# First layer of a hybrid decoder trunk: the next group's norm ahead of each unit's work, h taken block by block, weight requests placed anew

**Trace summary.** The page is one execution under the profiler, slowest core; times in us unless marked ns, Lnnn a source line. Parts: engine busy times, 40 slices in busy tenths (PEclk is TensorE's granted clock), DMA queues, the critical chain, the costliest instruction groups (busy, mean ns, idle before and its releaser), DMA issues.

```text
span 3662.6 us, 54485 instructions; the slowest of 8 cores (3650.4 to 3662.6 us)
## 1 busy us (share of the span) xinstructions
PE 3363.4 (92%) x18920; PEld 1628.6 (44%) x18920; DVE 1492.7 (41%) x2411; ACT 1801.8 (49%) x2783; POOL 780.5 (21%) x947
## 2 busy tenths in 40 slices
PE   3779889999989988999999858999998998899999
PEld 1445434444444433444445423444445554344444
DVE  2546534221456535211155457211246774431222
ACT  3657556224547555244436743443247885554322
POOL 2558501000022101000010032010017883100000
PEclk8989999999999999999999979999999999999999
DMA  6132222442320013343235402343312222133233
GB/s 138 18 41 30 30 31 33 52 56 37 47 30 13 13 18 41 47 58 40 36 45 119 111 12 29 53 58 41 39 24 32 30 30 30 24 41 40 36 41 104
DMA packets 259880, 160.03 MB, mean 44 GB/s; under 512 B 4768, under 2 KB 248736, under 8 KB 259616
## 3 DMA queue, kind: packets, MB, share of 16 engines
q0 software_dynamic: 225888, 116.24, 25.7%
q1 hardware_dynamic: 33728, 40.31, 3.5%
HBM read 255.98 MB, written 16.78 MB: 74 GB/s over the span
## 4 chain that ended last, share of the span: by engine, by line
PE 76%; DVE 8%; ACT 7%; issue 5%; DMA 2%; POOL 1%; DVEq 0%; ACTq 0%; POOLq 0%; SPq 0%
PE ps L429 73%; DVE hT L496 2%; DVE scr L1228 2%; ACT scr L1132 1%; ACT scr L1134 1%; ACT mixT L1122 1%; DVE xT L760 1%; PE ps L1403 1%; POOL scr L1312 1%; ACT scr L1126 1%; DVE mixT L692 1%; ACT scr L670 1%; ACT scr L673 1%; DMA wslot<-wup 1%; PE ps L1404 0%
## 5 line engine op out<-in xcount | busy, mean ns | idle before, releaser
L429 PE MATMUL ps<-hT,wslot 128*128 128x512 bf16 x6944 | 1568.1, 382 | 81.5 <-DVE mixT L692 37.3
L429 PE MATMUL ps<-mixT,wslot 128*128 128x512 bf16 (+1 forms) x4640 | 1071.7, 381 | 40.6 <-DVE xT L760 11.3
L429 PEld LDWEIGHTS ps<-hT,wslot 128*128 128x128 bf16 x6944 | 671.4, 98 | 884.6 <-issue 133.8
L820 DVE TENSOR_TENSOR xT<-ps,xT 128x512 f32<-128x512 f32 x512 | 351.7, 691 | 1191.7 <-PE ps L429 1191.7
L801 ACT ACTIVATE scr<-ps 128x512 f32<-128x512 f32 x512 | 304.8, 595 | 867.4 <-PE ps L429 865.9
L429 PEld LDWEIGHTS ps<-mixT,wslot 128*128 128x128 bf16 x4640 | 454.0, 98 | 597.0 <-issue 68.0
L429 PE MATMUL ps<-scr,wslot 128*128 128x512 bf16 (+1 forms) x1120 | 274.3, 370 | 0.0
L803 ACT ACTIVATE mixT<-scr 128x512 bf16<-128x512 f32 x384 | 241.7, 629 | 36.2 <-ACT scr L801 1.1
L416 POOL DMA_DIRECT2D wslot<-wdn x64 | 56.0, 874 | 734.9 <-PE ps L429 734.9
L416 POOL DMA_DIRECT2D wslot<-wup x64 | 56.2, 879 | 622.5 <-PE ps L429 622.5
L429 PE MATMUL ps<-scr,cstb 128*128 128x512 bf16 x462 | 144.5, 384 | 34.4 <-ACT scr L1503 9.5
(11 more groups left out here) (159 smaller groups left out, 3373.6 us busy)
## 6 DMA issues: line engine op xcount, KB each, us to landing
wslot<-wup POOLq DMA_DIRECT2D x64, 512.0 KB, 6.1
wslot<-wdn POOLq DMA_DIRECT2D x64, 512.0 KB, 6.1
wslot<-win POOLq DMA_DIRECT2D x53, 512.0 KB, 6.5
wslot<-wout POOLq DMA_DIRECT2D x24, 512.0 KB, 6.1
xT<-x SPq DMA_DIRECT2D x8, 1024.0 KB, 24.4
wslot<-wkv POOLq DMA_DIRECT2D x16, 512.0 KB, 6.4
y<-xT SPq DMA_DIRECT2D x6, 1024.0 KB, 4.2
ud<-scr SPq DMA_DIRECT2D x8, 512.0 KB, 6.8
```

What stands on the lines that cost most here:

```text
L429: ins = pe.e.matmul(out, a, b, start=i == 0, stop=i == len(pairs) - 1)
L820: dve.e.tensor_tensor(xT[:, o, gs(g)], ps[:, mlp_bank["dn", l, hp, o, g], :], xT[:, o, gs(g)], ALU.add).then_inc(*up("dnadd", (l, hp, o, g)))
```

**Timings so far.**

- time, median of 3 runs: 3663.76 us (3663.0 to 4234.9)
- profiled execution: 3664.24 us
- its span, slowest core: 3662.6 us (cores 3650.4 to 3662.6)
- TensorE busy: 3363.4 us, 92%
- ScalarE / VectorE / GpSimd busy: 49% / 41% / 21%
- chain that ended last: TensorE 76%, VectorE 8%, ScalarE 7%, issue 5%, DMA 2%, GpSimd 1%
- TensorE busy per 40th of the span (tenths), first eight: 3 7 7 9 8 8 9 9

**Task.**

```python
def rms_norm(x, g):
    y = xf * lax.rsqrt(jnp.mean(xf * xf, axis=-1, keepdims=True) + RMS_EPS)
    return y * g

for layer in range(DEPTH):            # SEQ 2048, D_MODEL 1024
    h = rms_norm(x, norm_mix_g[layer])
    memn = rms_norm(mem, mem_norm_g[layer])
    if kind == 0:
        proj = h @ a_w_in[idx]        # q, f, inp, gate: 8 heads of 128 each
        mix = hgrn2_mixer(...)        # f = lb + (1-lb) sigmoid; S = f S + k v^T; o = S^T q
                                      # per-head rms_norm(o) * silu(gate)
    xa = memory_cross_attention(proj[..., -512:], memn, xa_w_kv[layer], ...)
    x = x + concat([mix, xa]) @ w_out
    x = x + square(relu(rms_norm(x, norm_mlp_g[layer]) @ w_up)) @ w_down
```

**Modification.** In layer 0 the squares, Ln and Exp of group i+1's norm stand before unit i's own work on ScalarE, the squares also on GpSimd; TensorE's sum over ones stands between the two projections of unit i; VectorE's eight products are cut in four before unit i's work and four behind it. The sum over ones and the first projection of units 0 to 3 wait for each block as it is written, not for the last. GpSimd asks for one weight once the first half of x's first group has landed, and for the other four after the first squares; later requests are placed in other positions of its iteration. In the rows, L429 is the helper of all accumulated matmuls, L461 the squares, L496 the products that write h.

```diff
+    def proj_behind_norm(pe, b, wt, c0, l, w, g):
+
+        for kc in range(8):
+            pe.wait_ge(*at("nh", (l, w, g, kc)))
+            ins = pe.e.matmul(ps[:, b, :], wt[:, kc, c0:c0 + 128], hT[:, kc, gs(g)], start=kc == 0, stop=kc == 7)
+        return ins
...
     def nm_pe(pe, l, w, g, b):
         sq, _ = nm_bufs(w, g)
         pe.wait_ge(*hold(b, "nLn", (l, w, g)))
-        pe.wait_ge(*at("nsqP", (l, w, g, NPOOL[-1])))
-        pe.wait_ge(*at("nsqA", (l, w, g, 7)))
-        acc(pe, ps[:, b, :], [(onesb, sq[:, c, :]) for c in range(8)]).then_inc(*up("pe_nss", (l, w, g)))
+        for c in range(8):
+            pe.wait_ge(*at("nsqP" if c in NPOOL else "nsqA", (l, w, g, c)))
+            ins = pe.e.matmul(ps[:, b, :], onesb, sq[:, c, :], start=c == 0, stop=c == 7)
+        ins.then_inc(*up("pe_nss", (l, w, g)))
...
@@ hg_pe
-                if h == 0:
-                    pe.wait_ge(*h_ready(l, 0, g))
                 pe.wait_ge(*landed(W["fg", l][h]))
                 pe.wait_ge(*hold(BF_, "hE1", (l, i)))
-                proj(pe, BF_, wf, 0, g)
+                if h == 0:
+                    proj_behind_norm(pe, BF_, wf, 0, l, 0, g)
+                else:
+                    proj(pe, BF_, wf, 0, g)
+                if l == 0 and i < 3:
+                    nm_pe(pe, 0, 0, i + 1, BO_)
...
-            if l == 0 and i < 3:
-                nm_pe(pe, 0, 0, i + 1, BO_)
@@ hg_act
+            if l == 0 and i < 3:
+                nm_sq_act(act, 0, 0, i + 1)
+                nm_rs_act(act, 0, 0, i + 1)
             if i < NU:
                 fg = hg_FG(i)
                 act.wait_ge(*at("pe_hFG", (l, i)))
...
-            if l == 0 and i < 3:
-                nm_sq_act(act, 0, 0, i + 1)
-                nm_rs_act(act, 0, 0, i + 1)
@@ hg_dve
+            if l == 0 and i < 3:
+                nm_h_dve(dve, 0, 0, i + 1, range(4))
             if i < NU:
                 h = i // 4
                 fg, lf = hg_FG(i), hg_LF(i)
...
             if l == 0 and i < 3:
-                nm_h_dve(dve, 0, 0, i + 1)
+                nm_h_dve(dve, 0, 0, i + 1, range(4, 8))
@@ hg_pool
             if i == 0:
-                pool.wait_ge(*at("hE1", (l, 0)))
+                if l > 0:
+                    pool.wait_ge(*at("hE1", (l, 0)))
                 pool.e.memset(hg_rr[:, 0:1], 0.0).then_inc(*up("hrr0", l))
                 pool.wait_ge(*at("hrr0", l))
+            if l == 0 and i < 3:
+                nm_sq_pool(pool, 0, 0, i + 1)
+            if 2 <= i <= NU + 1:
+                load_until(pool, "pe_hQ", (l, i - 2))
...
-            if l == 0 and i < 3:
-                nm_sq_pool(pool, 0, 0, i + 1)
-            if 0 < i <= NU:
-                load_until(pool, "pe_hFG", (l, i - 1))
+            if i < NU:
+                load_until(pool, "pe_hFG", (l, i))
         load_until(pool, "pe_hQ", (l, NU - 1))
@@ program of GpSimd
             pool.e.dma_start(out=cstb[:], in_=cst_d[:, 0:NCB]).then_inc(*up("cstb", 0, 16))
-            load(pool, NSLOT)
+            pool.wait_ge(*at("x0", 0))
+            load(pool, 1)
             nm_sq_pool(pool, 0, 0, 0)
+            load(pool, NSLOT - 1)
```

**Predicted.** TensorE bounds the whole span, but the wait for each group's norm bounds layer 0's first units; loop 32 us plus the start's net gain make about 37, weight requests add 7: 44 us together, giving 3620 us, range 3605 to 3636.

**Outcome.** The kernel now needs 1.5% less time.

The kernel takes 3609.95 us (median of 3606.98, 3609.95 and 3610.46); against the kernel before, the ratio is 0.985, 95% interval [0.9836, 0.9864]: 54 us less. Executions in which one die ran at a lower granted clock are left out. The profiled execution took 3606.98 us.

The account below looks back on a forecast made before the run.

Parts of the forecast that it names:

- The start: Before unit 0's first projection: x lands about 6 us sooner, blocks give 2.5, 4 taken off for first weight and unit 2.
- The loop: Layer 0, first four units, each waiting for its group's norm: three turns fall from 24.6 to 14 us, saving 32 us.
- Blocks as written: Unit 0's first projection takes blocks of h as written and ends some 2.5 us earlier.
- a crowded unit 2: Layer 0, unit 2: its turn also carries units 0 and 1; shares a 4 us deduction with the later first weight.
- The weight requests: Requests come about one unit earlier; of TensorE's 10.9 us wait for the memory keys' weights, 7 us come back.
- The way to the other side: Late weights and GpSimd's earlier squares stall units 0 to 3 and later by more than the loop saves: 3675 us; slower: 0.01.
- Nothing took it up later: After the early gains: all 44 us fall ahead of every later stage, so none of it is absorbed.

**Why the direction and the range held, and one term was far off.**

The forecast was 3620 us, 44 less than before; measured were 3610, 54 less. The main cause is what the forecast named: most of the norm of the next token group came out of the path between two units, and its blocks are taken as they are written. Read on one core, three turns from the first projection of one unit (one head, one group of 512 tokens) to that of the next went from 73.7 us to 38.1: 36 us. The start gave 2.6 more, and the place of the weight requests the other 18. With only the order of the norm put back the kernel took 3629 to 3633 us and unit 0's output came 21.7 us later; with only the block waits undone 3619 us (one run) and 10.4 later; with only the later weight requests put back 3628 us.

- **The loop: the size nearly right, the path not.** Three turns were to save 32 us, from 24.6 to 14 us each. They saved 35.6: the turns took 10.9, 12.0 and 15.3 us. The forecast put in series the sum over ones (3.6), the second projection (2.9), the gate arithmetic (3.6), the last four blocks of h (2.7) and handovers (1). In the first turn, from 31.21 to 42.09 us, the chain is the sum over ones (1.7), Ln and Exp with their handovers (1.6), the first four blocks (3.2), 0.9 of gate arithmetic, and the last four blocks with the last matmuls behind them (3.5). The second projection and most of the gate arithmetic run beside it, while Ln, Exp and the first four blocks, which the forecast left out, stand in it; that the two errors nearly cancel is luck. The sum over ones was priced at 3.59 us, as the trace before has it, eight matmuls at the lower level of the clock (1.2 GHz). In the changed kernel it stands in the chain with 1.74, 3.01 and 1.81 us and the second projections take 1.89, which is the upper level (2.4 GHz). Between 50 and 75 us the granted clock is 0.86 where it was 0.69, and TensorE is busy 20.17 us of the 25 where it was 13.05; with the order of the norm put back the second projection of unit 1 takes 3.62 us. The third turn is the longest since TensorE's matmuls and VectorE's state updates for the earlier units come first, so that the blocks of h begin only at 61.85 us, 7.8 after the turn's start; in the first turn they begin after 3.3.
- **Blocks as written: the step was half seen.** The forecast counted 2.5 us once, at unit 0's first projection, for no longer waiting for the last block. Without the new order the block waits save 4.8 us in each of three turns; on top of it 8.8 us in all.
- **The start: the pieces were wrong, their sum too high by 2 us.** The forecast gave 6 us for x, which would no longer share its transfers, and 2.5 for the blocks, less 4 for the first weight and for a crowded unit 2: 4.5 in all. In fact the first group's x was complete some 3 us earlier, and the first weight, asked for at 11.75 us behind x, took 15.84 us to land; TensorE, idle for 10.8 us, started when it came. Unit 0's first projection ends 2.6 us earlier. With the five loads asked for at once, as before, it ends another 0.8 earlier and the kernel is no faster (3612.8 us, one run): x of the first group then lands at 19.1 us in place of 14.2, and later groups wait for theirs. Between 25 and 50 us the transfers run at 239 to 245 GB/s in all three kernels, so asking in another order moved the lateness from one load to another. The Trainium skill, DMA: Bandwidth & Descriptors, section "Issuing engines are not separate DMA queues", says that transfers asked for by SyncE and by GpSimd run on the same 16 DMA engines and interleave. The trace agrees: the same kind of load takes 15.84 us beside x and the four other first weights, and 5.56 us in the kernel before at 219.47 us, where x is long in place.
- **The weight requests: the failed step.** The forecast had 7 us back, out of one wait of 10.9 us for the memory keys' weights. What came back is 17.7 us (medians of the eight cores, unit 31 against unit 0). The forecast left out a second line of the same view, 6.7 us of waits for the projections' weights, though GpSimd asks for both kinds in the same places; and it took off a third of the first for no reason that a row gave. The two lines whole make 17.6 us. With the requests put back where they were, waits of 11.0 and 8.5 us returned, at the same units, and 18.1 us of time with them. So it is the place in GpSimd's order of work that held the loads up: in the kernel with the requests put back the two last loads of the memory keys' weights go out together at 160.87 us, just ahead of their use; in the changed one at 130.25 and 144.08.
- **The way to the other side did not come.** Late weights and GpSimd's earlier squares were to stall the units. The late first weight cost its wait in unit 0 alone, and GpSimd's work slowed single blocks of h by less than 1 us each (last section). From unit 12 of layer 0 on, each unit takes as long as before: the distance on one core stays within 0.4 us from unit 11 to unit 31.
- **Nothing took it up later.** 54 us were gained at the end of layer 0's units, 56 at the first unit of layer 3, 54 in the whole. The 2 us between are within what cores of one run differ by (3650.4 to 3662.6 us before), and no cause for them was looked for.

**What to carry to other kernels.**

Where an early stage is a loop of waits, look for the operation that only the next turn needs and start it as soon as its input is there; then let the consumer wait piece by piece, since the two overlap but are not the same gain (26.8 us by the order and 14.3 by the waits alone, 35.6 together). When summing up what is left in series, follow the path again from each handover: an operation that moves can leave the path, and one that stood beside it can enter. A load's request waits in the issuing engine's program order: a wait for weights in the middle of a kernel can be cured by moving the request up in that order to where its slot comes free, with no other change (18 us here). Before sizing such a cure, add up all waits that the same engine's requests cause. Do not count on a new order of loads where the transfers are already full; here it made no gain.

**What the runs showed of the hardware.**

Two blocks of unit 0's h on VectorE took twice their time in the changed kernel. VectorE's blocks between 18 and 26 us (min/median/max in ns), and GpSimd's squares in that stretch:

```profile
L504 DVE SCALAR_TENSOR_TENSOR hT<-xT,vec,mixT x8: 740/741/1609, 18.6 to 24.1; 128x512 bf16<-128x512 f32 x8
```

```profile
19.30 1.03 POOL L476 TENSOR_TENSOR mixT<-xT 128x512 bf16<-128x512 f32 x1 [0.27 <-POOL scr L1274]
...
23.54 1.55 POOL L476 TENSOR_TENSOR mixT<-xT 128x512 bf16<-128x512 f32 x1 [3.21 <-DMA xT<-x]
```

Six of the eight blocks take 0.74 to 0.75 us. The one that starts at 19.27 takes 1.61 us and the last one, at 24.12, 1.52 us, and both run beside a square on GpSimd. The block at 23.45 also meets the second square and is no slower; there it is the square that takes 1.55 us in place of 1.03. In the kernel before, where the squares never ran beside h, all 32 blocks take 0.74 or 0.75 us. The Trainium skill, SBUF — State Buffer, section "Who interferes with whom", says that a VectorE instruction with two inputs in SBUF contends with a GpSimd instruction that reads SBUF. The trace agrees, with 0.87 us for a square of 1.03 us. For unit 0 it was hidden behind the wait for the first weight, but not in the turns, where the first block of unit 1 meets a square and stands in the chain:

```profile
33.14 2.04 POOL L476 TENSOR_TENSOR mixT<-xT 128x512 bf16<-128x512 f32 x2 [7.91 <-DMA xT<-x]
34.54 1.18 DVE L504 SCALAR_TENSOR_TENSOR hT<-xT,vec,mixT 128x512 bf16<-128x512 f32 x1 [8.90 <-ACT mixT L498]
```

It costs 0.44 us there. In the third turn a block beside a cast on GpSimd (62.07 to 63.06 us) takes 1.10 us, 0.36 more than the others.
